# Adding the squares of three norms further on VectorE before the product with ones

### Which function is being tuned?

```python
def rmsnorm(x, g):
    xf = x.astype(jnp.float32)
    y = xf * lax.rsqrt(jnp.mean(xf * xf, axis=-1, keepdims=True) + EPS)
    return (y * g.astype(jnp.float32)).astype(x.dtype)
...
    x = x + rmsnorm(merged @ w_o[i], post_mix_g[i])      # MIX
    h = rmsnorm(x, pre_ffn_g[i])                         # EPSN
    f = jnp.square(jax.nn.relu(h @ w_ff1[i])) @ w_ff2[i]
    x = x + rmsnorm(f, post_ffn_g[i])                    # FFO
```

### Which lines change?

MIX now adds its squares by four (three adds and 1 product per four chunks), EPSN and FFO add all eight in a running sum (seven adds, 1 product). Per stream and pass MIX goes from 4 adds and 4 products to 6 and 2, and EPSN and FFO each from 6 and 2 to 7 and 1. A square now waits for the adds that free its slot of the three, in MIX too.

```diff
--- before.py
+++ after.py
@@ -34,7 +34,7 @@
 POOL_WINDOWS = (2, 4, 8, 16)
 
 PRE, MIX, EPSN, FFO, PLE = range(5)
-GRP = (1, 2, 4, 4, 1)
+GRP = (1, 4, 8, 8, 1)
 
 
 class Sig:
@@ -188,14 +188,14 @@
 
 def sq_parts(dc):
 
-    return (1, 2, 3, 2)[dc % 4]
+    return (1, 2, 3, 2, 3, 2, 3, 2)[dc]
 
 
 def dsq(j, dc):
 
     if j == MIX:
-        return dc // 2
-    return (4 if j == EPSN else 10) + 3 * (dc // 4) + dc % 4 - 1
+        return 3 * (dc // 4) + dc % 4 - 1
+    return (6 if j == EPSN else 13) + dc - 1
 
 
 def build_nc():
@@ -283,7 +283,7 @@
         dH, dP, dT = pair("dH", 8), pair("dP", 8), pair("dT", 8)
         dBn, dGa, dGb = pair("dBn", 4, [5, 4, 4, 4]), pair("dGa", 8), pair("dGb", 8)
         dPA, dPm, dPB = pair("dPA", 8), pair("dPm", 8), pair("dPB", 8)
-        dO, dSq, dF = pair("dO", 8), pair("dSq", 16), pair("dF", 32)
+        dO, dSq, dF = pair("dO", 8), pair("dSq", 20), pair("dF", 32)
         dM, dR, dE, dEp = pair("dM", 12), pair("dR", 16), pair("dE", 8), pair("dEp", 3)
         dInit, dVb = sig("dInit", [3, 0, 0, 0]), pair("dVb", 8, v_halo)
         dWs, dMask, dFold = sig("dWs", 3), sig("dMask", 8), sig("dFold", [16, 16, 0, 0])
@@ -669,14 +669,14 @@
                     q.wait_ge(*(mO if j == MIX else mF2)[s](p, dc))
                 if GRP[j] == 1:
                     out = T.u(1, dc, a, b)
-                elif GRP[j] == 2:
-                    out = T.part(2 + dc % 2, a, b)
-                    if dc >= 2:
-                        q.wait_ge(*dSq[s](p, dsq(j, dc - 1 - dc % 2)))
+                elif GRP[j] == 4:
+                    out = T.part((1, 2, 3, 2)[dc % 4], a, b)
+                    if dc >= 3:
+                        q.wait_ge(*dSq[s](p, dsq(j, {3: 1, 4: 3, 5: 3, 6: 3, 7: 5}[dc])))
                 else:
                     out = T.part(sq_parts(dc), a, b)
                     if dc >= 3:
-                        q.wait_ge(*dSq[s](p, dsq(j, {3: 1, 4: 3, 5: 3, 6: 3, 7: 5}[dc])))
+                        q.wait_ge(*dSq[s](p, dsq(j, dc - 2)))
                 e.activation(out=view(out, cbl), in_=src, func=AF.Square).then_inc(aSq[s].hit(p, 8 * j + dc), 1)
 
             def o_copy(s, p, j, oc):
@@ -1231,12 +1231,15 @@
                 g, T = SPAN[p][s], S[s]
                 for dc in every:
                     q.wait_ge(*aSq[s](p, 8 * j + dc))
-                    if GRP[j] == 2:
-                        s0, t, out = T.part(2, *g.r), T.part(3, *g.r), T.u(1, dc // 2, *g.r)
+                    if GRP[j] == 4:
+                        s0, t = T.part(1, *g.r), T.part((1, 2, 3, 2)[dc % 4], *g.r)
+                        out = T.u(1, dc // 4, *g.r) if dc % 4 == 3 else s0
+                        if dc % 4 > 1:
+                            q.wait_ge(*dSq[s](p, dsq(j, dc - 1)))
                     else:
                         s0, t = T.part(1, *g.r), T.part(sq_parts(dc), *g.r)
-                        out = T.u(1, dc // 4, *g.r) if dc % 4 == 3 else s0
-                        if dc % 4 > 1:
+                        out = T.u(1, 0, *g.r) if dc == 7 else s0
+                        if dc > 1:
                             q.wait_ge(*dSq[s](p, dsq(j, dc - 1)))
                     e.tensor_tensor(out=out, in0=s0, in1=t, op=ALU.add).then_inc(dSq[s].hit(p, dsq(j, dc)), 1)
 
@@ -1377,6 +1380,8 @@
                 pb(A, p, 4, 5, 6, 7)
                 for oc in (0, 2, 4, 6):
                     o_copy(A, p, MIX, oc)
+                    if oc % 4:
+                        sq_add(A, p, MIX, oc)
                     sq_add(A, p, MIX, oc + 1)
                 pb(B, p, 4)
                 mul(A, p, MIX, 0)
@@ -1395,18 +1400,21 @@
                 sq_add(B, p, MIX, 1)
                 add(A, p, MIX, 6)
                 o_copy(B, p, MIX, 2)
+                sq_add(B, p, MIX, 2)
                 sq_add(B, p, MIX, 3)
                 sq_add(A, p, EPSN, 1)
                 o_copy(B, p, MIX, 4)
                 sq_add(B, p, MIX, 5)
                 sq_add(A, p, EPSN, 2)
                 o_copy(B, p, MIX, 6)
+                sq_add(B, p, MIX, 6)
                 sq_add(B, p, MIX, 7)
                 sq_add(A, p, EPSN, 3)
                 mul(B, p, MIX, 0)
                 relu_sq(A, p, 0, 1)
                 add(B, p, MIX, 0)
                 relu_sq(A, p, 2)
+                sq_add(A, p, EPSN, 4)
                 sq_add(A, p, EPSN, 5)
                 relu_sq(A, p, 3)
                 mul(B, p, MIX, 2)
@@ -1429,6 +1437,7 @@
                 ffn_eps(A, p, 1)
                 sq_add(B, p, EPSN, 3)
                 relu_sq(B, p, 0, 1, 2, 3, 4)
+                sq_add(B, p, EPSN, 4)
                 sq_add(B, p, EPSN, 5)
                 relu_sq(B, p, 5)
                 sq_add(B, p, EPSN, 6)
@@ -1447,7 +1456,7 @@
                               (A, 5), (A, 6), (A, 7)):
                     if oc % 2 == 0:
                         o_copy(s, p, FFO, oc)
-                    if oc % 4:
+                    if oc:
                         sq_add(s, p, FFO, oc)
                 ffn_mean(A, p)
                 mul(A, p, FFO, 0)
```

### What does the profiler show before the change?

The page is one execution under the profiler, slowest core; times in us unless marked ns, Lnnn a source line. Parts: engine busy times, 40 slices in busy tenths (PEclk is TensorE's granted clock), DMA queues, the critical chain, the costliest instruction groups (busy, mean ns, idle before and its releaser), DMA issues.

```text
span 2072.9 us, 30646 instructions; the slowest of 8 cores (2068.0 to 2072.9 us)
## 1 busy us (share of the span) xinstructions
PE 2018.4 (97%) x10744; PEld 1027.7 (50%) x10744; DVE 1125.1 (54%) x1801; ACT 836.4 (40%) x1338; POOL 81.7 (4%) x155
## 2 busy tenths in 40 slices
PE   6999999999999999999999999999999999999996
PEld 4566656666555444444444444444444444444442
DVE  2667484213865848421576666741177575753137
ACT  4462163212756316321474614531166540742125
POOL 0000000000000000000000000000000000000000
PEclk9999999999999999999999999999999999999998
DMA  9446335444433634645485443434344434345332
GB/s 194 77 66 128 62 62 93 82 77 77 92 62 62 132 62 69 100 72 94 93 215 142 102 74 70 84 69 82 61 102 74 72 82 79 62 74 100 63 70 82
DMA packets 37380, 182.09 MB, mean 88 GB/s; under 512 B 3440, under 2 KB 6640, under 8 KB 19440
## 3 DMA queue, kind: packets, MB, share of 16 engines
q0 software_dynamic: 22768, 147.87, 41.0%
q1 hardware_dynamic: 13920, 31.17, 4.7%
q10 hardware_dynamic: 544, 1.08, 0.2%
HBM read 311.19 MB, written 12.58 MB: 156 GB/s over the span
## 4 chain that ended last, share of the span: by engine, by line
PE 88%; DVE 4%; issue 3%; ACT 3%; DMA 2%; DVEq 0%; ACTq 0%; POOLq 0%; SPq 0%
PE PS L366 69%; PE PS L383 10%; PE PS L450 5%; PE PS L403 1%; DMA WB<-wst 1%; PE PS L491 1%; DVE XA L1274 1%; PE PS L459 1%; ACT U1B L680 1%; ACT U1A L680 1%; PE PS L477 1%; DMA XA<-xT 0%; PE PS L409 0%; DVE XB L1266 0%; DVE U1B L1241 0%
## 5 line engine op out<-in xcount | busy, mean ns | idle before, releaser
L366 PE MATMUL PS<-U0A,WB 128*128 128x512 bf16 (+2 forms) x2304 | 402.0, 334 | 2.3 <-ACT U56A L749 1.7
L366 PE MATMUL PS<-U0B,WB 128*128 128x512 bf16 x1792 | 395.6, 379 | 0.0
L366 PEld LDWEIGHTS PS<-U0A,WB 128*128 128x128 bf16 x2304 | 223.6, 98 | 166.4 <-issue 3.4
L366 PEld LDWEIGHTS PS<-U0B,WB 128*128 128x128 bf16 x1792 | 173.8, 98 | 203.7
L794 ACT ACTIVATE TMP<-PS 128x512 f32<-128x512 f32 (+1 forms) x256 | 150.6, 598 | 238.6 <-PE PS L366 213.2
L680 ACT ACTIVATE U1A<-PS 128x512 f32<-128x512 f32 (+1 forms) x64 | 37.2, 599 | 423.4 <-PE PS L383 216.8
L1533 POOL DMA_DIRECT2D WB<-wst x137 | 72.5, 530 | 1847.9 <-PE PS L366 1272.6
L366 PE MATMUL PS<-U3A,WB 128*128 128x512 bf16 (+1 forms) x640 | 118.2, 338 | 0.0
L366 PE MATMUL PS<-U3B,WB 128*128 128x512 bf16 x512 | 117.7, 379 | 0.0
L1241 DVE TENSOR_TENSOR U1A<-U1A 128x512 bf16<-128x512 f32 (+3 forms) x64 | 44.3, 691 | 98.1 <-ACT U1A L680 98.1
L366 PE MATMUL PS<-U2A,WB 128*128 128x512 bf16 (+1 forms) x480 | 91.6, 338 | 0.0
(11 more groups left out here) (206 smaller groups left out, 2776.8 us busy)
## 6 DMA issues: line engine op xcount, KB each, us to landing
WB<-wst POOLq DMA_DIRECT2D x131, 1024.0 KB, 9.2
WB<-wst POOLq DMA_DIRECT2D x8, 512.0 KB, 5.6
wfold<-WB SPq DMA_DIRECT2D x4, 1024.0 KB, 5.0
outT<-XA SPq DMA_DIRECT2D x16, 256.0 KB, 4.5
outT<-XB SPq DMA_DIRECT2D x16, 256.0 KB, 5.6
WB<-wfold POOLq DMA_DIRECT2D x4, 1024.0 KB, 5.0
XB<-xT SPq DMA_DIRECT2D x4, 512.0 KB, 6.9
U2A<-wsT SPq DMA_DIRECT2D x4, 512.0 KB, 6.3
```

Of the source, the lines that this page charges most:

```text
L366: m = e.matmul(PS[:, bk, 0:w], WB[:, b, k * kstride + fi * 128: k * kstride + (fi + 1) * 128], rhs(k, c0, c0 + w), start=(k == 0), stop=(k ...
```

### How fast was the old version?

| | before |
|---|---|
| time, median of 3 runs | 2074.84 us |
| span of the profiled execution | 2072.9 us |
| TensorE busy, share of span | 2018.4 us, 97% |
| VectorE busy | 1125.1 us, 54% |
| ScalarE busy | 836.4 us, 40% |
| granted TensorE clock, this core | 0.997 |
| 786.00 to 798.00 us (end of MIX of B, second pass): TensorE / VectorE / ScalarE busy | 11.35 / 11.47 / 9.58 us |
| 798.00 to 818.00 us (start of the FFN): TensorE / VectorE / ScalarE busy | 20.00 / 16.12 / 14.95 us |

### What was predicted before the run?

TensorE, busy 97% of the span, was taken to bound the kernel. The sum was 3.4 us (EPSN, FFO) + 1.2 (MIX of A) - 4.6 (MIX of B), or nothing: 2075 us, range 2070.5 to 2079.5.

### Did it help?

Run time stayed within half a per cent, up by 0.32%.

The changed kernel took 2082.32 us, the median of seven runs (2079.84 to 2083.35), beside 2076.63 us for the kernel before, the median of seven; the ratio is 1.0032 with an interval of 1.0022 to 1.0042. It is slower by about 6.6 us. Runs in which one die was held at a lower clock, two of the seven of the kernel before, are left out of every ratio and mean here; the other five have a median of 2075.29 us.

A forecast was written before the change was run, and what follows sets the result against it.

The forecast's parts named there:

- within 0.2%: Whole kernel: the case of a time within 0.2% of the kernel before, given a chance of 0.66.
- the cost of B's later norm: MIX norm of B: the final product starts 0.9 to 1.4 us later, 3.6 to 5.6 us over four passes.
- The strongest way to a slower kernel: After B's late MIX sum: TensorE waits again for VectorE, some 1.5 us a pass more, for 2081 us; slower had 0.19.
- their 16 products: EPSN and FFO norms: the products with ones taken away there, 0.215 us each, give 3.4 us.
- hides: EPSN and FFO norms: squares come far apart, so one more add on VectorE costs no time.
- A gain of 1.2 us: MIX norm of A: 0 to 0.3 us of wait against 0.43 us saved, about 1.2 us over four passes.
- The path to B's late add: MIX of B: chunk 2's add pushes chunk 3's, which squares 4 and 5 await; chunk 6's add precedes the last.

### Why was the prediction wrong?

The prediction was no change, 2075 us, with 2079.5 us as its upper end; the measured 2082.32 us lies above that, and the kernel is slower by 0.32% where within 0.2% was held likeliest.

**The main cause**, shown: the MIX norm of B with adds by four. Its last add on VectorE ends later, TensorE stands idle there for 10.9 us over the four passes in place of 4.1, and at 14 of the 32 such waits of the eight cores its clock falls to half. With this one norm put back to adds by two, and everything else kept changed, the kernel took 2073.45 us, 0.9986 (0.9975 to 0.9997) of the kernel before.

**The step that failed: a wait was priced at its length.** The prediction took the cost of B's later norm as 3.6 to 5.6 us, with 4.6 in its sum, and stopped there. The length was nearly right: counted from the start of the FFN product in which it stands, the last product comes 5.8 us later over the four passes, just above the upper end. Most of what is missing is the granted clock. With the wait of 2.6 to 3.0 us filled by 40 small products, which bring nothing forward, the ratio went from 1.0032 to 1.0011 and the clock stayed at 1.00: about 4 us of the 6.6 us are matmuls behind the wait that ran at half clock, where the profile counts them as busy. Without it the kernel would have stayed at about 2078 us, inside the predicted range. In the profiled execution of the changed kernel the lower clock takes 1.7 to 5.2 us of a core, and the time is that of the slowest core; in the mean of the eight cores' spans filling the wait gave back 2.8 of 6.1 us. The strongest way to a slower kernel, as the prediction had it, was a second wait at the start of the FFN, for 2081 us; that this is near the measured time is luck, for the trace shows little of such a wait: 0.4 us at the first FFN product of B in the second pass, and in the first pass a wait of 1.9 us in place of 1.0 behind a multiply of VectorE, which the kernel with the FFN norms alone changed has as well and which so is not the doing of B's MIX norm.

**The FFN norms were mis-sized.** The prediction gave their 16 products 3.4 us, as their one more add "hides". Measured with the FFN norms alone changed: 2073.79 us, ratio 0.999 (0.9979 to 1.0001), about 2 us, and 1.3 us in the mean of the eight cores' spans. Where the product taken away was all that covered the next dependence, it gives nothing: at the FFO norm of B the single product starts 0.19 us after TensorE is free for it, which is nearly all of the 0.215 us that it saved. And at the EPSN norm of A the added add does not hide: counted from its first product the next matmul comes 0.07 to 0.23 us later than before (core 6), and 0.66 us later in the first pass, where TensorE's wait for VectorE grew from 1.03 to 1.92 us. Only the EPSN norm of B and the FFO norm of A, half of the 16 products, paid as predicted.

**The MIX norm of A was about right**, as far as the traces show. A gain of 1.2 us was expected. In the second pass the two products took 0.43 us for 0.86 with no wait, and the ratio with A's MIX changed beside the FFN norms was 0.9986 against 0.999 with the FFN norms alone: some 0.8 us, less than the intervals can tell, and that with falls of the clock on four of eight cores in the first pass that cost 0.8 us in the mean of the cores.

**The sum by what was measured:** 5.8 us of B's later norm, less 2 us for the FFN norms and 0.8 us for A, gives 3.0 us; with the wait filled 2.3 us were measured. With 4 us for the clock that makes 7.0 us, beside the 6.6 us measured. Each of these medians is uncertain by some 2 us (the interval of the filled kernel runs from 0.9999 to 1.0024), so the shares are rough; that both the wait and the clock have a part is shown by the traces.

**The path to B's late add was read rightly.** The squares of chunks 4 and 5 wait for the add of chunk 3, which the new add of chunk 2 pushes back (ScalarE idle 1.41 us there), and the add of chunk 6 stands ahead of the last. From the start of the FFN product to the last product of the norm it is 4.74 us in place of 3.18, 1.56 us more (1.2 to 1.57 in the four passes); 0.9 to 1.4 us had been forecast. That it is the point at which TensorE asks, and not the work on VectorE, was shown by moving that point: with all adds and products of the change kept and the product with ones asked for 8 matmuls later, the kernel took 2073.4 us, 0.9988 (0.9978 to 0.9998) of the kernel before.

### What carries over to other kernels?

Work moved from the engine that bounds a kernel to a half-idle one pays only where the result isn't already the last to come: look at the wait in front of each instruction to be saved, one place at a time, and leave out those that already wait (here 8 of 32 products made the loss, and 8 more gave next to nothing). When TensorE's wait grows to some microseconds, add to its length what the lower clock may cost behind it, and look for it in the length of the matmuls that follow, not in idle time. Where such a wait can't be avoided, first ask for the result later in the matmul stream; that was worth 9 us here for a change of one number.

### What did the runs show of the hardware that was not expected?

- The same wait brings the lower clock on one core and not on the next: of 32 waits of 2.5 to 3.04 us, alike from core to core, 14 came with half clock, and each fall cost about 1.7 us (24 matmuls in 7.03 in place of 5.34 us). Behind the waits of 0.65 to 1.8 us of the kernel before, it stayed at 1.00 in all 32. In the first pass of the kernel that asks 8 matmuls later, with a wait of 2.9 to 3.1 us and one of up to 2.48 us soon behind it, it fell on all eight cores. And with B's MIX norm put back it fell on four of eight cores in the first pass at a wait of 2.05 us, 5 us behind one of 0.86 us: a wait need not be 2.5 us long.
- Two adds of a running sum, the second of which reads the result of the first, took 1.48 us from start to end, where adds of the two streams one behind the other start 0.60 us apart (795.10 behind 794.50 in the kernel with B's MIX norm put back): about 0.2 us for the dependence (1.48 - 0.68 = 0.80 us from start to start).
